# A decoder layer on one core: order of VectorE's selection rounds, of the key turns and of the conv products, and another page lookup

## The diff under test

Five orders change, and one computation. (1) `vector_jobs`: after each of VectorE's other jobs one waiting selection round is done, where before rounds were placed by a running estimate of time and the rest of a tile's rounds stood in one block ahead of the first unit that needs them; conv taps are spread by 1.1 us each. (2) `sample_jobs`: the four turns of the next group's keys stand between this group's `QK`, `EX`, `PT`, `PV` and `OS`; the waits on turned keys are counted by a table, `TURN`, and GpSimd asks for the keys of one token as soon as that token's last keys are turned. (3) `interleaved`: 14 us of prompt work ahead of the first sample piece, 8 before. (4) Page lookup: VectorE compares the page numbers with all 32 page columns in one instruction per chunk, and GpSimd multiplies by the page table in one; before, GpSimd did both with 32 instructions. The sums that follow are the same. Chunks 1, 2 and 3 are looked up at conv steps 19, 39 and 46 of 60, before at 24, 38 and 42. (5) `PRODUCTS`: a conv product for every 2.3 us of estimated TensorE time, where before each prompt job carried two and each other job one. The hunks left out only replace `9 * g + ...` by `TURN[...]`, and add TensorE durations for projections to `cost`.

```diff
@@ -174,11 +174,10 @@
 
 def sample_jobs():
 
-    jobs = []
+    jobs = [("T", 0, j) for j in range(GQ)]
     for g in range(NGR):
-        jobs += [("T", g, 0), ("T", g, 1)]
-        jobs += [("OS", g - 1)] if g else []
-        jobs += [("T", g, 2), ("T", g, 3), ("QK", g), ("EX", g), ("PT", g), ("PV", g)]
+        turned = [[("T", g + 1, j)] if g + 1 < NGR else [] for j in range(GQ)]
+        jobs += [("QK", g)] + turned[0] + [("EX", g)] + turned[1] + [("PT", g)] + turned[2] + [("PV", g)] + turned[3] + [("OS", g)]
     return jobs
 
 
@@ -186,8 +185,8 @@
 
     rest, pieces = prompt_jobs(), sample_jobs()
     per = sum(cost(j) for j in rest) / len(pieces)
-    jobs, credit = [], 8.0
-    while rest and credit > 0:
+    jobs, credit = [], 14.0
+    while credit > 0:
         credit -= cost(rest[0])
         jobs.append(rest.pop(0))
     credit = 0.0
@@ -197,7 +196,7 @@
         while rest and credit > 0:
             credit -= cost(rest[0])
             jobs.append(rest.pop(0))
-    return jobs + rest + [("OS", NGR - 1)]
+    return jobs + rest
 
 
 def schedule():
@@ -255,67 +254,49 @@
 
 def vector_jobs():
 
-    jobs, later = [], [("conv", c, w) for c in range(PCONV, CC) for w in range(CW)]
-    clock = 0.0
-
-    def take(until):
-        while later and (until is None or clock < until):
-            clock_of(later[0])
-            jobs.append(later.pop(0))
-
-    def clock_of(job):
-        nonlocal clock
-        clock += {"conv": 1.3, "round": 0.35 * job[1] + 0.4, "bias": 0.5}[job[0]] if job[0] in ("conv", "round", "bias") else 0.0
-    done = 0.0
+    jobs, taps, rounds = [], [("conv", c, w) for c in range(PCONV, CC) for w in range(CW)], []
+    ahead = 0.0
+
+    def add(*job):
+        jobs.append(job)
+        if rounds:
+            jobs.append(rounds.pop(0))
+
     for job in JOBS[P4:P5]:
         kind, a = job[0], job[1:]
         if kind == "pi":
-            if later and later[0][0] == "conv":
-                take(None)
-            jobs.append(job)
-            clock += 0.17 * (a[0] + 1) + 0.1
+            jobs += taps
+            taps = []
+            add(*job)
             if a[1] == H - 1:
-                later += [("round", a[0], r) for r in range(TOPP // 8)] + [("bias", a[0])]
+                rounds += [("round", a[0], r) for r in range(TOPP // 8)] + [("bias", a[0])]
         elif kind == "qk":
-            while any(j[0] == "bias" and j[1] <= a[0] // H for j in later):
-                clock_of(later[0])
-                jobs.append(later.pop(0))
-            jobs.append(("unit", a[0]))
-            jobs += [("weigh", a[0] - 1)] if a[0] else []
-            jobs += [("weigh", a[0])] if a[0] == UNITS - 1 else []
-            clock += 0.4 * (a[0] // H + 1) + 0.5
-        elif kind == "cv":
-            while any(j[0] == "conv" for j in later):
-                clock_of(later[0])
-                jobs.append(later.pop(0))
-            jobs.append(("cstat", a[0]))
-            clock += 1.5
-        elif kind == "croot":
-            jobs.append(("cnorm", a[0]))
-            clock += 1.2
-        elif kind == "cn":
-            jobs.append(("csilu", a[0]))
-            clock += 0.6
+            while any(j[0] == "bias" and j[1] <= a[0] // H for j in rounds):
+                jobs.append(rounds.pop(0))
+            add("unit", a[0])
+            if a[0]:
+                add("weigh", a[0] - 1)
+            if a[0] == UNITS - 1:
+                add("weigh", a[0])
+        elif kind in ("cv", "croot", "cn"):
+            add({"cv": "cstat", "croot": "cnorm", "cn": "csilu"}[kind], a[0])
         elif kind in ("cbP", "cbS", "abP"):
-            jobs.append(job)
-            clock += {"cbP": 0.8, "cbS": 0.2, "abP": 1.5}[kind]
-        elif kind == "QK":
-            jobs.append(("max", a[0]))
-            clock += 0.8
-        elif kind == "PT":
-            jobs.append(("sum", a[0]))
-            clock += 0.2
-        elif kind == "PV":
-            jobs.append(("om", a[0]))
-            clock += 0.8
-        done += cost(job)
-        take(done)
-    take(None)
-    return jobs
+            add(*job)
+        elif kind in ("QK", "PT", "PV"):
+            add({"QK": "max", "PT": "sum", "PV": "om"}[kind], a[0])
+        ahead += cost(job)
+        while taps and ahead > 0:
+            jobs.append(taps.pop(0))
+            ahead -= 1.1
+    return jobs + rounds
 
 
 VJOBS = vector_jobs()
 NUM = {j: n for n, j in enumerate(RINGED)}
+TURN = {}
+for _j in JOBS:
+    for _t in range({"T": 2, "PT": 1}.get(_j[0], 0)):
+        TURN[_j + (_t,)] = len(TURN)
 
 
 def after(*job):
@@ -372,14 +353,16 @@
 
 
 CHUNKS = [(0, 80), (80, 160), (160, 224), (224, TOPS)]
-MAP_AT = {1: 24, 2: 38, 3: 42}
+MAP_AT = {1: 19, 2: 39, 3: 46}
 CLEN = PRE + NP + NB * (PRE + NQ) - PRE
 PRODUCTS = {}
-_n = 0
-for _j in RINGED[NUM[("bP", 1, 0)]:]:
-    _take = min(2 if _j[0][-1] == "P" else 1, PCONV * CW - _n)
+_n, _due = 0, 0.0
+for _j in RINGED[NUM[("bP", 1, 0)]:NUM[("offs",)]]:
+    _due += cost(_j) / 2.3
+    _take = min(int(_due), PCONV * CW - _n)
     PRODUCTS[_j] = range(_n, _n + _take)
     _n += _take
+    _due -= _take
 assert _n == PCONV * CW
 GROUP_AT = {g[2]: n for n, g in enumerate(WGROUPS)}
 PG0 = GROUP_AT[("pg", 0, 0)]
@@ -817,12 +800,8 @@
                 w = c1 - c0
                 hot = view(hot_at, (PAGES, w))
                 pl.wait_ge(page_ready, i + 1)
-                if i:
-                    pl.wait_ge(row_ready, i)
                 n = 5 * i
-                for page in range(PAGES):
-                    ins = nc.gpsimd.tensor_scalar(hot[:, page], lst[:, 0, c0:c1], float(page), ptf[:, page:page + 1], ALU.is_equal, ALU.mult)
-                ins.then_inc(hot_step, 1)
+                nc.gpsimd.tensor_tensor(hot, hot, ptf.unsqueeze(2).to_broadcast([P, PAGES, w]), ALU.mult).then_inc(hot_step, 1)
                 half = PAGES // 2
                 for j in range(4):
                     pl.wait_ge(hot_step, n + 1 + j)
@@ -864,9 +843,9 @@
 
             pl.wait_ge(drained, after("offs"))
             for g in range(NGR):
-                if g:
-                    pl.wait_ge(k_turned, 9 * g - 1)
                 for j in range(GQ):
+                    if g:
+                        pl.wait_ge(k_turned, TURN[("T", g - 1, j, 1)] + 1)
                     for t in range(2):
                         n = g * GQ + j
                         pl.indirect_dma_start(kunit[:, 2 * j + t, :], None, I["cache_k"],
@@ -986,7 +965,7 @@
             def turn_keys(g, j):
                 pe.wait_ge(k_in[j], 32 * (g + 1))
                 for t in range(2):
-                    m = 9 * g + 2 * j + t
+                    m = TURN[("T", g, j, t)]
                     if m >= 2:
                         pe.wait_ge(k_act, m - 1)
                     for c in range(CC):
...
@@ -1667,7 +1646,12 @@
                         sub = idxu[:, c0:c1]
                         V.tensor_scalar(L[5].bitcast(U32)[:, c0:c1], sub, 63, None, ALU.bitwise_and)
                         step(V.tensor_scalar(L[4].bitcast(U32)[:, c0:c1], sub, 6, None, ALU.logical_shift_right))
-                        V.tensor_copy(page[:, c0:c1], L[4].bitcast(U32)[:, c0:c1]).then_inc(page_ready, 1)
+                        step(V.tensor_copy(page[:, c0:c1], L[4].bitcast(U32)[:, c0:c1]))
+                        n = CHUNKS.index((c0, c1))
+                        if n:
+                            dve.wait_ge(row_ready, n)
+                        V.tensor_tensor(view(hot_at, (PAGES, c1 - c0)), page[:, c0:c1].unsqueeze(1).to_broadcast([P, PAGES, c1 - c0]),
+                                        C["pagecol"].unsqueeze(2).to_broadcast([P, PAGES, c1 - c0]), ALU.is_equal).then_inc(page_ready, 1)
                         V.tensor_scalar(key[:, c0:c1], sub, 2.0, C["par"], ALU.mult, ALU.add)
                         step(V.tensor_scalar(L[6][:, c0:c1], L[5].bitcast(U32)[:, c0:c1], 2.0, C["par"], ALU.mult, ALU.add))
             dve.wait_ge(row_ready, len(CHUNKS))
```

More of the change, by code:

```diff
@@ L135, in cost @@
     kind, a = job[0], job[1:]
-    wide = {"gcP": 6.9, "gcS": 1.8, "gaP": 6.9, "gaS": 1.8, "cbP": 3.5, "cbS": 0.9, "abP": 3.5, "T": 0.9, "QK": 3.4, "EX": 0.0,
+    wide = {"bP": 6.9, "bS": 1.8, "aP": 6.9, "aS": 1.8, "kP": 6.9, "kS": 1.8, "qP": 6.9, "qS": 1.8, "ktok": 1.1, "v": 3.5, "gcP": 6.9, "gcS": 1.8, "gaP": 6.9, "gaS": 1.8, "cbP": 3.5, "cbS": 0.9, "abP": 3.5, "T": 0.9, "QK": 3.4, "EX": 0.0,
             "PT": 0.5, "PV": 2.7, "OS": 0.9, "cv": 0.5, "croot": 0.0, "cn": 0.5, "ncS": 0.5, "ncP": 0.5}
@@ L1006, in logits @@
                 pe.wait_ge(qz_ready, 2 * g + 2)
-                pe.wait_ge(k_act, 9 * g + 8)
+                pe.wait_ge(k_act, TURN[("T", g, GQ - 1, 1)] + 1)
                 for c in range(CC):
@@ L1014, in turn_weights @@
             def turn_weights(g):
-                m = 9 * g + 8
+                m = TURN[("PT", g, 0)]
                 pe.wait_ge(bexp_done, g + 1)
@@ L1022, in values @@
             def values(g):
-                pe.wait_ge(k_act, 9 * g + 9)
```

(3 more changed lines are left out.)

## The program it belongs to

```python
a_glu, b_glu, q, k, v, qi, ki, wi, g_c, g_a = jnp.split(h @ w_in, IN_SPLITS, axis=-1)
glu = a_glu * jax.nn.sigmoid(b_glu)
c = jax.nn.silu(layer_norm(causal_depthwise_conv(buf, conv_w, conv_b), lnc_g, lnc_b))   # 31 taps
...
def select_keys(scores, q_pos, topk):          # prompt: 128 of up to 512 keys; sample: 256 of 4104
    masked = jnp.where(admissible, scores, -jnp.inf)
    _, idx = lax.top_k(masked, topk)
...
phys = jnp.take_along_axis(page_table, (pidx // page).reshape(B, -1), axis=1).reshape(pidx.shape)
kg = jnp.where(sel, cache_k[layer, phys, off], gather_rows(k_new, nidx))
vg = jnp.where(sel, cache_v[layer, phys, off], gather_rows(v_new, nidx))
return attend_selected(q, kg, vg, valid)       # softmax over the selected keys
```

## Baseline

| what | value |
|---|---|
| time, median of 3 (lowest, highest) | 1801.66 us (1799.67, 1804.29) |
| the profiled execution's own time, its span | 1817.38 us, 1815.5 us |
| busy in the span: TensorE, VectorE, ScalarE, GpSimd | 1387.1, 707.5, 443.2, 616.4 us |
| 250 to 400 us (150 us): TensorE, VectorE, GpSimd busy; granted clock | 112.62, 106.62, 122.76; 0.83 |
| 400 to 500 us: the same | 81.12, 45.77, 61.44; 0.89 |
| 500 to 600 us: the same | 59.39, 53.51, 28.61; 0.67 |
| 600 to 700 us: the same | 59.07, 57.32, 27.00; 0.74 |
| 700 to 800 us: the same | 69.53, 48.73, 30.29; 0.83 |
| 800 to 900 us: the same | 86.80, 19.80, 46.69; 0.91 |
| 900 to 1000 us: the same | 87.88, 5.56, 48.26; 0.97 |
| 1000 to 1100 us: the same | 79.07, 20.11, 28.05; 0.80 |

### One profiled run, no edit

The page is one execution under the profiler, slowest core; times in us unless marked ns, Lnnn a source line. Parts: engine busy times, 40 slices in busy tenths (PEclk is TensorE's granted clock), DMA queues, the critical chain, the costliest instruction groups (busy, mean ns, idle before and its releaser), DMA issues. The chain is left out here.

```text
span 1815.5 us, 19165 instructions
## 1 busy us (share of the span) xinstructions
PE 1387.1 (76%) x7353; PEld 792.9 (44%) x7353; DVE 707.5 (39%) x1346; ACT 443.2 (24%) x925; POOL 616.4 (34%) x657
## 2 busy tenths in 40 slices
PE   5799997868755584948888879739978777699950
PEld 5535554634422242424434338638754333344420
DVE  3269999624564625462000211153331111112218
ACT  2521253222227732423333211021111000011110
POOL 2100789967422132423545410000043132333420
PEclk9899997879867587969999978958989888899985
DMA  7502121124422133523545542270129987878703
GB/s 226 181 24 73 47 70 60 42 66 118 124 84 86 47 111 95 157 81 102 171 142 163 162 134 93 66 309 31 36 99 365 353 325 305 353 277 329 305 17 140
DMA packets 91481, 270.90 MB, mean 149 GB/s; under 512 B 18160, under 2 KB 54760, under 8 KB 80824
## 3 DMA queue, kind: packets, MB, share of 16 engines
q1 hardware_dynamic: 52944, 159.35, 23.8%
q0 software_dynamic: 35968, 107.07, 19.0%
q10 hardware_dynamic: 2479, 3.27, 0.6%
HBM read 294.68 MB, written 23.00 MB: 175 GB/s over the span
## 5 line engine op out<-in xcount | busy, mean ns | idle before, releaser
L964 PE MATMUL ps<-arena 128*128 128x64 f32 (+3 forms) x1216 | 351.9, 455 | 32.2 <-ACT arena L1477 17.0
L964 PEld LDWEIGHTS ps<-arena 128*128 128x128 f32 (+1 forms) x1216 | 195.3, 205 | 187.0 <-issue 160.0
L1277 PE MATMUL ps<-arena 128*64 128x256 f32 x1568 | 208.5, 413 | 60.7 <-DMA arena<-in_w_gu,arena 58.9
L880 POOL DMA_INDIRECT arena<-in_cache_v,arena x128 | 126.3, 987 | 203.0 <-PE ps L1031 168.6
L872 POOL DMA_INDIRECT arena<-in_cache_k,arena x128 | 123.4, 964 | 177.8 <-PE ps L993 141.2
L1277 PEld LDWEIGHTS ps<-arena 128*64 128x64 f32 x1568 | 116.0, 148 | 150.0 <-DMA arena<-in_w_gu,arena 69.7
L970 PE MATMUL ps<-arena 128*128 128x256 f32 (+5 forms) x640 | 137.6, 381 | 9.4 <-ACT arena L1477 8.7
L1343 ACT ACTIVATE arena<-ps 128x256 f32<-128x256 f32 (+5 forms) x148 | 60.8, 420 | 339.1 <-PE ps L1137 78.9
L926 POOL DMA_INDIRECT scr_ypair<-arena x49 | 50.5, 1030 | 264.0 <-ACT arena L1597 261.1
L970 PEld LDWEIGHTS ps<-arena 128*128 128x128 f32 (+1 forms) x640 | 113.9, 204 | 33.0 <-ACT arena L1477 9.1
L848 POOL TENSOR_TENSOR arena<-arena 128x816 f32<-128x816 f32 x58 | 102.9, 1775 | 27.5 <-DVE arena L1701 11.2
(11 more groups left out here) (307 smaller groups left out, 1805.0 us busy)
## 6 DMA issues: line engine op xcount, KB each, us to landing
arena<-in_w_gu SPq DMA_DIRECT2D x32, 2048.0 KB
arena<-in_w_dn SPq DMA_DIRECT2D x32, 1024.0 KB
arena<-in_w_in SPq DMA_DIRECT2D x20, 1024.0 KB
arena<-in_w_attn_out SPq DMA_DIRECT2D x8, 512.0 KB
arena<-in_w_o SPq DMA_DIRECT2D x4, 1024.0 KB
arena<-in_w_pg SPq DMA_DIRECT2D x4, 1024.0 KB
arena<-scr_ypair SPq DMA_DIRECT2D x4, 1024.0 KB, 6.3
arena<-in_x_prompt SPq DMA_DIRECT2D x4, 512.0 KB, 12.0
```

The source lines that it names most:

```text
L880: pl.indirect_dma_start(vunit[:, 2 * j + t, :], None, I["cache_v"], bass.IndirectOffsetOnAxis(ap=offs[:, t, n:n + 1], axis=0)).then_inc(v_ ...
L964: mm = nc.tensor.matmul(out, w[:, k], hT[:, k, a:b], start=(k == 0), stop=(k == KC - 1))
L1277: mm = nc.tensor.matmul(PS[2 + p % 2][64 * half:64 * half + 64, 0:2 * P], xT[:, p % 3, j, 64 * h:64 * h + 64], w[:, k, half, :], start=(k ...
```

## A guess before measuring

From key lists to last sample group no engine is full; TensorE waits for VectorE and ScalarE handshakes and in-order ScalarE product jobs. 50 + 10 + 25 - 5 - 16 = 64 us gained, so about 1737 us, between 1685 and 1792 us.

## On the chip

Slower: a run takes 1.1% more time than it did.

| | before | changed |
|---|---|---|
| time, median of ten runs (lowest, highest) | 1806.55 us (1798.94, 1818.99) | 1827.19 us (1823.14, 1833.09) |
| ratio to before, 95% interval | | 1.0109 [1.0079, 1.0140] |
| span of the profiled execution | 1815.5 us | 1830.9 us |

What follows compares the result with a forecast made beforehand.

Steps and rivals of the forecast that it cites:

- I count 1 us for each of 16 groups: Sample groups: the next group's first turn follows the logits closely, its keys asked for after eight value gathers; 16 us lost.
- a gain of 10 us from turns that fill the wait for exponentials: TensorE at the turned weights: the turn of the next keys fills some of an 18.6 us wait; 10 us gained.
- The length of the row of value gathers: GpSimd's gathers: 10.5 us from the first value gather to the first key gather.
- 50 us of waits: Selection on VectorE: one round per job splits the blocks behind TensorE's 56.5 us wait for weighed probabilities; 50 us gained.
- some 25 us of clock: Granted clock, 0.67 to 0.74 from 500 to 700 us: fewer waits give back about 25 us, an estimate.
- forecast 5 us lost: Lists some 11 us sooner, but the products' 17.0 us TensorE stall falls before three more value jobs; offsets about 5 us later.
- Late groups already follow each other at 32 us: Late sample groups: 32 us apart with little idle TensorE time, so nothing more comes from there.
- The way to the other side: 51 selection pieces unhidden between units, with later offsets and slower key gathers, outweigh the blocks: about 1825 us; slower, chance 0.10.

## Review

### Why the prediction was wrong

The change made the kernel slower, 1827.2 us against 1806.6, because the next group's keys are turned right behind this group's logits while GpSimd still asks for them behind the eight value gathers of the group between. With that turn order (and GpSimd asking token by token) alone the kernel before went from 1806.3 to 1872.9 us; with nothing but the first three tokens' key gathers moved ahead of the value gathers the changed kernel went from 1827.2 to 1714.3 us. The prediction was 1737 us.

- **The step that failed: "I count 1 us for each of 16 groups", 16 us for keys that come late, against a gain of 10 us from turns that fill the wait for exponentials.** The 10 us came: of that wait's 18.6 us, 8.3 us are left, now for copies of turned keys. But in sum the new turn order cost 67 us alone, and 53 us by the other measure (the changed kernel with the old turns took 1774.3 us, with GpSimd still asking token by token). The length of the row of value gathers, 10.5 us, was read rightly, and the trace shows the keys some 15 us after the first value gather. What was missed is that this closes a loop. Values of one group free the value buffer; then come eight value gathers, then the keys; the turn, in order on TensorE, holds up the prompt work and the next values behind it. So the wait comes back, ten times in the 16 groups, and three costs hang on it: 38.5 us of waiting for keys, matmuls at the lower clock behind some of these waits (the granted clock between the last prompt unit and the end of the groups fell from 0.93 to 0.85; a turn took 1.97 us instead of 1.09), and signals that come late.
- **Nothing in the prediction priced the late signals.** Key and value gathers that went out in two rows of eight now go out in one row of sixteen, 20 us long. Once such a row has run for some microseconds, TensorE's signals reach the other engines late: the logits' by 127 us in sum over the groups, before 48 us. In the changed order ScalarE's copies of the next group's keys, and behind them TensorE's turns, wait for that signal. Asking for the keys only after the logits' signal doubled the waits for keys (38.5 to 74.7 us) and still saved 29 us, while the logits' signal was late by only 27 us in sum. That the late signal is what costs in a long row is the nearest reading; no run changes it alone.
- **One selection round after each of VectorE's jobs: forecast 50 us of waits and some 25 us of clock, measured 44 us in all.** The direction was right, both sizes were not. With VectorE's new list alone TensorE's wait for weighed probabilities fell from 56.5 to 35.8 us: 21 us of the 50, as the pieces themselves lie on the chain between units. Another 15 us came from TensorE's waits for ScalarE (81.5 to 66.2 us); the list also spreads the conv taps, and the runs do not part the two. The clock's 25 us did not come: TensorE's work in the interleaved part kept it busy for 479.9 us, before for 486.7, and for 479.2 with the lookup and the products alone, which made the kernel no faster.
- **The lookup and the products: forecast 5 us lost.** The order of events was read rightly: the key lists came 12 us sooner (372.2 against 384.5 us), and the offsets 4 us later (423.3 against 419.2), since the products stall TensorE ahead of three more value jobs. But alone these parts moved the time by a ratio of 0.9982 [0.9962, 1.0003]; the shift did not show in the end.
- **"Late groups already follow each other at 32 us [...], so nothing more comes from there" was wrong both ways.** The changed kernel took them at 37.7 us, and with the gathers in the order in which their buffers come free at 28.1 us.
- **The way to the other side was named with nearly the right time, 1825 us, and for the most part the wrong reason.** The selection's pieces were to eat the gain; they cost less than the blocks that they replace. Of its parts only the slower key gathers held.

All of GpSimd's gathers run in one queue of the profile (from 880 to 1000 us of the changed kernel q0, software_dynamic, carries 12.59 MB, which is the 48 gathers of 128 rows of 2 KB issued then). The Trainium skill, "DMA: Bandwidth & Descriptors", section "SWDGE vs HWDGE vs iDMA", says that only one queue is allocated for DMAs that GpSimd's software describes. The trace agrees. But it was not that queue that held the keys back: the key gathers stood, not yet issued, behind GpSimd's own wait of 22.8 us for the values' buffer, and the first went out 1.25 us behind the last value gather. The Trainium skill, same page, section "Rules for kernel authors", advises to issue a DMA early and to wait on its semaphore late; the 113 us between the two orders of the same gathers bear that out.

Around a wait for keys that ended at 942.4 us the granted clock was 0.84 and then 0.50 in the two 5 us slices from 940 to 950 us, in which TensorE was busy for 2.6 us of 10, and 1.00 in the two before. The Trainium skill, "TensorE: Matmul & The Clock Gate", section "HAM oscillation — how this bites in real kernels", tells of a kernel that falls to the lower clock at each wait for data. The trace agrees here, and behind a wait of 8.5 us, where a turn took 1.97 us instead of 1.09.

### What to carry to other kernels

When a consumer of a transfer is moved earlier, find out where its request stands in the issuing engine's order: a free buffer is of no use behind a wait for another buffer. Put the requests of an engine that issues in order in the order in which their buffers come free, and count the loop from buffer to request to data to consumer, not the single wait. And a reordering that loses by itself can gain together with another one, so it has to be tried in both forms. Here the new turns lost 53 us (1774.3 to 1827.2 us) with the gathers as they were; with the gathers reordered too the kernel stands 60 us below the one with the old turns (1714.3 us). How much of that the reordered gathers would win with the old turns was not run.

### What the runs showed that was not expected

- TensorE's signals come late while a long row of gathers is being issued, and then often in bundles some 0.06 us apart, about 3 us after the last of sixteen gathers. Early in a row they came sooner: logits recorded to end 3 us into a row of eight were signalled 1.2 us later in the kernel before (939.6 and 940.8 us, row from 936.6 us). Whether those matmuls or only their signals stand still, the records cannot tell, as the ends of matmuls are modelled. But late in such a row matmuls start late too: in the row that ended at 947.2 us, with its keys there since 942.4 us, TensorE started a gate job's matmuls in ones and twos some 1.4 us apart and waited between them for nothing that the profile shows, until the signals came at 950.1 us. Why is open.

```profile
942.42 1.12 PE L972 MATMUL ps<-arena 128*128 128x128 f32 x8 [3.48 <-DMA arena<-in_cache_k,arena]
944.38 0.49 PE L943 MATMUL ps<-arena 128*128 128x64 f32 x2 [0.83 <-issue]
945.81 0.27 PE L943 MATMUL ps<-arena 128*128 128x64 f32 x1 [0.94 <-issue]
947.21 0.49 PE L943 MATMUL ps<-arena 128*128 128x64 f32 x2 [1.14 <-issue]
948.61 0.27 PE L943 MATMUL ps<-arena 128*128 128x64 f32 x1 [0.91 <-issue]
950.01 2.19 PE L943 MATMUL ps<-arena 128*128 128x64 f32 x10 [1.13 <-issue]
```

- The last group of the changed kernel shows the late signal where TensorE has no other work: logits recorded to end at 1078.9 us, and the signal at 1084.2 us, while GpSimd issued its last eight gathers (1074.4 to 1084.1 us).
- A compare and select over 32 pages costs GpSimd 14.80 us as 32 instructions of 128x32, and 1.90 us as one multiply of 128x1024, with the compare on VectorE.
